# One decoder layer on eight cores: the inner blocks of a triangular inversion moved from TensorE to VectorE

## The diff under test

Levels 0 to 3 of the inversion go away. In their place, ScalarE copies the 32 x 32 diagonal blocks of `a_m` into `sig` (`a_twice`, each block once for each half), TensorE transposes them (two bursts of 64 products, `block_diagonals`), ScalarE copies the result into `lhs` (`blocks`), and VectorE solves all blocks at once by forward substitution: 31 steps of one product and one subtraction (`solved`). TensorE transposes the result back (64 products, `solved_back`); then the levels of 32 and 64 follow as before. The unit matrix that the substitution begins from is made on GpSimd. GpSimd's taps now wait for `solved` in place of `v_conv`.

Much else is put in another order: the values' convolution on VectorE comes earlier; the values' transposes (`value_tokens`) come right after pool_vg, and their scaling moves from VectorE to ScalarE; gate_a becomes the fill of the first chunks; gate_o stands ahead of proj_a in the weights' order; `mem_normed` moves from level 4 to the end of the chunk loop; the masking of `ws` moves to GpSimd; and the lent places are given out in another order, so that `rows` is first filled by unit 46 and not by unit 36.

```diff
-         ("gate_a", 8), ("proj_p", 4), ("proj_c", 4), ("proj_a", 4), ("gate_o", 8), ("proj_o", 4),
+         ("gate_a", 8), ("proj_p", 4), ("proj_c", 4), ("gate_o", 8), ("proj_a", 4), ("proj_o", 4),
...
-        (RING + 4 + end("gate_a", 6), end("xk", 4) - 1),
-        (RING + 1 + end("gate_a", 2), None),
-        (RING + 2 + end("gate_a", 4), None),
-        (RING + 3 + end("gate_a", 6), None),
-        (RING + 5 + end("proj_c"), None),
...
+        (RING + 1 + end("pool_vg"), end("xk", 4) - 1),
+        (RING + 2 + end("gate_c"), None),
+        (RING + 3 + end("gate_c"), None),
+        (RING + 4 + end("proj_c"), None),
+        (RING + 5 + end("proj_c"), None),
...
+        places = ([ring[:, n, :] for n in range(RING)] + [mem_buf[:, 1, :], buf[:, 0, :], buf[:, 6, :], buf[:, 4, :], rows[:, 8:8 + 2 * D]]
...
+            lent_free = [(unit_done, end("kv")), (s["v_t"], HEADS), (s["lv_t"], 2 * HEADS), (s["lv_p"], 2 * HEADS),
+                         (s["mem_ready"], 2), (s["s_mm"], 2 * (NC - 1)),
...
+            def block_diagonals(part):
+                for col in range(16 * part, 16 * part + 16):
+                    for q in range(4):
+                        at = slice(32 * q, 32 * q + 32)
+                        ins = t.matmul(ps[at, 4 + part, col % 16 * 32:(col % 16 + 1) * 32], a_twice[at, col, :], ident[at, at],
+                                       start=True, stop=True)
+                ins.then_inc(s["diag_t"], 1)
+            def solved_back():
+                pe.wait_ge(s["solved"], 1)
+                pe.wait_ge(s["v_tok"], HEADS)
+                for k in range(16):
+                    for q in range(4):
...
-            pool_vg(range(0, 4))
+            pool_vg(range(0, 2))
             with_history(0, a_tok).then_inc(s["branch_tr"], 1)
-            pool_vg(range(4, KT))
+            pe.wait_ge(s["a_diag"], HEADS)
+            block_diagonals(0)
+            pool_vg(range(2, 5))
+            block_diagonals(1)
+            pool_vg(range(5, KT))
+            value_tokens()
...
+            q_own()
+            q_history()
+            pool_sums()
+            u_dgate(range(0, KT))
+            gate_p([0, 1, 2])
+            pool_weights()
+            solved_back()
+            gate_p([3, 4])
+            level_products(0, 32)
...
             # gpsimd
             pool.wait_ge(s["a_feat"], 1)
-            pool.wait_ge(s["v_conv"], 2)
+            pool.wait_ge(s["solved"], 1)
...
             # scalar
+            for h in range(HEADS):
+                act.wait_ge(s["a_ready"], h + 1)
+                for q in range(4):
+                    at = slice(32 * q, 32 * q + 32)
+                    twice = a_twice[at].rearrange("p s (e m) -> p e m s", e=2)[:, :, 4 * h:4 * h + 4, :]
+                    ins = a.activation(twice, a_m[at, h, :, at].unsqueeze(1).to_broadcast([32, 2, NC, 32]), ACT.Copy)
+                ins.then_inc(s["a_diag"], 1)
+            for n in range(2):
+                act.wait_ge(s["diag_t"], n + 1)
+                copy(lhs[:, n, :], ps[:, 4 + n, :], "a_diag")
...
             # vector
+            dve.wait_ge(s["pool_made"], POOL_MADE["x_odd"])
+            for i in range(31):
+                if i % 16 == 0:
+                    dve.wait_ge(s["a_diag"], HEADS + i // 16 + 1)
+                n, w = 31 - i, i // 2 + 1
+                step = prod[:, 0:n * w].rearrange("p (r k) -> p r k", k=w)
+                done(v.tensor_tensor(step, blocks[:, i, i + 1:32].unsqueeze(2).to_broadcast([P, n, w]),
+                                     solved[:, i, 0:w].unsqueeze(1).to_broadcast([P, n, w]), ALU.mult))
+                ins = v.tensor_tensor(solved[:, i + 1:32, 0:w], solved[:, i + 1:32, 0:w], step, ALU.subtract)
+                done(ins) if i < 30 else ins.then_inc(s["solved"], 1)
+            dve.wait_ge(s["diag_t"], 3)
+            done(v.tensor_copy(x_c.rearrange("p h c t -> p (h c) t"), ps[:, 6, :].rearrange("p (t m) -> p m t", m=16)))
             v.transpose(buf[:, 4, HALF:D], buf[:, 4, 0:HALF]).then_inc(s["x0"], 1)
...
-            level(4, meanwhile=mem_normed)
...
+            a_layer_norm()
+
             done(v.tensor_tensor(q_std[up, 8:12], q_std[up, 4:8], q_std[up, 4:8], ALU.mult))
-            branch(2)
+            mem_normed()
```

More of the change, by code:

```diff
@@ L89 @@
 SPLITS = 3
+POOL_MADE = {name: n + 1 for n, name in enumerate("x_zero x_even x_odd y_zero ws".split())}
 NTH = {}
@@ L126 @@
 _at = 0
-for _name, _n in [("ident", P), ("tri", P), ("mask", P), ("causal", OWN), ("level0", 32), ("unit", 32), ("levels", 4 * 16),
+for _name, _n in [("ident", P), ("tri", P), ("mask", P), ("causal", OWN), ("parity", 2),
                   ("pool", 8 * OWN), ("fold", P)]:
@@ L683, in _, with quarters_back @@
                                            start=True, stop=True)
                     ins.then_inc(s["lv_p"], 1)
+            def quarters_back():
+                pe.wait_ge(s["x_q64"], 4)
+                for h in range(HEADS):
+                    pe.wait_ge(s["lv_y"], h + 1)
+                    for c in range(NC):
+                        ins = t.transpose(ps[0:64, 4 + h, c * 64:(c + 1) * 64], y_m[0:64, h, c, 0:64], ident[0:64, 0:64])
+                    ins.then_inc(s["x_q64_t"], 1)
+            q_own()
@@ new lines, in _ @@
+            q_history()
[6 more added lines that the diff above has]
+            level_products(0, 32)
+            gate_p([5, 6, 7])
+            q_features()
+            level_corrections(0, 32)
+            gate_c([0, 1, 2])
+            quarters_back()
+            mix()
+            gate_c([3])
+            level_products(1, 64)
+            gate_c([4, 5])
+            level_corrections(1, 64)
@@ L725, in _, with state_update @@
                         ins.then_inc(s["u_mm"], 1)
[L726 to L737 removed]
+            def state_update(c):
                 for h in range(HEADS):
@@ L1371, in level @@
-                if n < 32:
-                    for h in range(HEADS):
-                        dve.wait_ge(s["lv_y"], lv * 4 + h + 1)
-                        at = slice(h * P, (h + 1) * P)
-                        v.transpose(buf[:, 4, at], buf[:, 4, HALF + h * P:HALF + (h + 1) * P]).then_inc(s["lv_x"], 1)
+                    for first, second in halves_of(n):
+                        half = y_m[first, h, :, second]
+                        ins = v.tensor_tensor(half, half, ps[first, 4 + h, 256:256 + NC * n].rearrange("p (c t) -> p c t", c=NC),
+                                              ALU.subtract)
@@ L1450, in with_queries @@
                 done(v.tensor_scalar(q_std[up, 4:8], q_std[up, 4:8], float(P) ** -0.5, None, ALU.mult))
[L1452 to L1456 removed]
+            dve.wait_ge(s["vg_gelu"], 1)
+            layer_norm(0, vn[:, :], slice(0, P), 1)
+            level_masks(0, 32)
+            vg_normed()
+            dve.wait_ge(s["pool_made"], POOL_MADE["y_zero"])
+            level_done(0, 32)
+            q_conv((0, 1))
+            level_masks(1, 64)
+            q_conv((2, 3))
+            level_done(1, 64)
             def branch(i):
@@ L1529, in _ @@
             dve.wait_ge(s["c_ready"], 4)
+            branch(2)
             branch(3)
```

353 lines of the change are left out of this document (142 added, 211 removed).

## The program it belongs to

```python
a = jnp.where(strict, jnp.einsum('bnhid,bnhjd->bnhij', kb, k) * decay, 0.0)
sol = lax.linalg.triangular_solve(a + jnp.eye(C), rhs, left_side=True,
                                  lower=True, unit_diagonal=True)
u, w = sol[..., :Dv], sol[..., Dv:]
def step(state, xs):                      # one chunk after the other
    v_new = u_n - einsum('bhck,bhkv->bhcv', w_n, state)
    o_n = einsum(qd_n, state) + einsum(attn_n, v_new)
    state = state * exp(gl_n) + einsum('bhck,bhcv->bhkv', kd_n, v_new)
```

## Where the time went without the edit

| what | value |
|---|---|
| median of 2 runs | 372.81 us (372.36 to 373.26) |
| the profiled execution's own time | 373.96 us |
| span of its slowest core (core 3), which the rows show | 372.2 us |
| spans of the eight cores | 359.8 to 372.2 us |
| mean granted TensorE clock of core 3 | 0.893 |
| busy: TensorE, VectorE, ScalarE, GpSimd | 90%, 38%, 28%, 13% |
| DMA | 105.22 MB, mean 283 GB/s |

### Profiler output for the unedited kernel

How to read it: one execution, slowest core, us unless ns; L and a number is a source line. 1 busy time by engine, 2 the same in 40 slices (tenths; PEclk the granted TensorE clock), 3 DMA queues, 4 the chain that set the end, 5 groups by cost and what they waited for, 6 DMA issues and landing times.

```text
span 372.2 us, 6612 instructions; the slowest of 8 cores (359.8 to 372.2 us)
## 1 busy us (share of the span) xinstructions
PE 334.6 (90%) x2879; PEld 179.4 (48%) x2879; DVE 141.3 (38%) x330; ACT 105.7 (28%) x202; POOL 48.6 (13%) x67
## 2 busy tenths in 40 slices
PE   0899999999988979699999999998999999996664
PEld 0588888465564345355555553333855333331111
DVE  2676986365036865574155531111330100000002
ACT  4663290550322405363011124122331211210001
POOL 0000000010003998890000000000000000000000
PEclk9999999988867767657788888999999999999998
DMA  7999990899979966759999499999999999999991
GB/s 194 292 327 273 272 337 34 209 299 334 292 195 292 265 202 228 229 166 297 311 333 343 154 301 309 335 342 344 340 343 335 337 338 337 339 341 335 340 365 52
DMA packets 16014, 105.22 MB, mean 283 GB/s; under 512 B 1904, under 2 KB 2416, under 8 KB 3952
## 3 DMA queue, kind: packets, MB, share of 16 engines
q1 hardware_dynamic: 14832, 101.57, 84.6%
q10 hardware_dynamic: 1152, 3.22, 2.8%
HBM read 104.51 MB, written 0.26 MB: 282 GB/s over the span
## 4 chain that ended last, share of the span: by engine, by line
PE 80%; DMA 12%; issue 3%; DVE 2%; ACT 2%; SPq 0%; DVEq 0%; ACTq 0%
PE ps L362 34%; DMA late_ring<-wall 9%; PE ps L476 4%; PE ps L398 4%; PE ps L401 4%; PE ps L406 4%; PE ps L355 4%; PE ps L671 3%; DMA buf<-x_t 3%; PE ps L484 3%; PE ps L682 3%; PE ps L521 2%; PE ps L827 2%; PE ps L801 2%; PE ps L849 2%
## 5 line engine op out<-in xcount | busy, mean ns | idle before, releaser
L362 PE MATMUL ps<-ring,h_last 128*64 128x512 f32 x136 | 47.3, 804 | 0.2 <-issue 0.2
L398 PE MATMUL ps<-x_hi,w_hi 128*128 128x512 f32 x64 | 27.7, 433 | 9.5 <-ACT w_hi L928 8.9
L401 PE MATMUL ps<-x_lo,w_hi 128*128 128x512 f32 x64 | 27.0, 422 | 0.0
L918 POOL TENSOR_TENSOR tap_tmp<-a_feat,cols 128x256 f32<-128x256 f32 x31 | 21.2, 685 | 39.9 <-DVE buf L1230 37.5
L920 POOL TENSOR_TENSOR a_conv<-tap_tmp,a_conv 128x256 f32<-128x256 f32 x30 | 24.7, 825 | 2.4
L362 PE MATMUL ps<-ring,lhs 128*64 128x512 f32 x104 | 24.3, 605 | 0.4 <-DVE lhs L1542 0.4
L1535 DVE TENSOR_TENSOR resid<-resid,ps 128x256 f32<-128x256 f32 x6 | 2.3, 418 | 55.2 <-PE ps L362 55.2
L362 PEld LDWEIGHTS ps<-ring,h_last 128*64 128x64 f32 x136 | 11.8, 174 | 20.4 <-issue 19.9
L1230 DVE SCALAR_TENSOR_TENSOR buf<-buf,cols 128x509 f32<-128x509 f32 (+2 forms) x24 | 19.8, 823 | 0.8
L398 PEld LDWEIGHTS ps<-x_hi,w_hi 128*128 128x128 f32 x64 | 13.2, 206 | 13.7 <-ACT w_hi L928 9.6
L406 PE MATMUL ps<-x_hi,w_lo 128*128 128x512 f32 x64 | 16.0, 394 | 0.0
(11 more groups left out here) (294 smaller groups left out, 515.9 us busy)
## 6 DMA issues: line engine op xcount, KB each, us to landing
ring<-wall SPq DMA_DIRECT2D x58, 1024.0 KB, 14.2
buf<-wall SPq DMA_DIRECT2D x18, 1024.0 KB, 23.1
late_ring<-wall SPq DMA_DIRECT2D x9, 1024.0 KB, 22.9
rows<-wall SPq DMA_DIRECT2D x4, 1024.0 KB, 21.0
mem_buf<-wall SPq DMA_DIRECT2D x3, 1024.0 KB, 8.7
buf<-x_t SPq DMA_DIRECT2D x4, 512.0 KB, 10.6
ring<-wall SPq DMA_DIRECT2D x4, 512.0 KB, 18.9
rows<-rows_d ACTq DMA_DIRECT2D x1, 1088.0 KB, 14.4
```

The source lines that it names most:

```text
L362: ins = t.matmul(ps[e * 64:e * 64 + 64, bank, :], left, w[:, e * HALF:(e + 1) * HALF], start=first, stop=last)
L398: t.matmul(ps[:, n % HEADS, :], w, x_hi[:, k, :], start=k == 0, stop=False)
L401: t.matmul(ps[:, n % HEADS, :], w, x_lo[:, k, :], start=False, stop=False)
L918: g.tensor_tensor(tap_tmp[:, :, :], a_feat[:, :, at:at + OWN], w, ALU.mult).then_inc(pool_step, 1)
```

## Timing with the edit

New time over old: 0.960, so faster.

The changed kernel takes **357.18 us** (median of 11 runs, 354.78 to 366.75) beside 372.21 us for the kernel before on the same chip (10 runs): a ratio of **0.960, 95% interval 0.956 to 0.963**. On the chip of a later control run the ratio was 0.978 (0.967 to 0.988). The profiled execution took 358.77 us, 1.6 above the median.

A forecast was written before the change was run, and what follows sets the result against it. The prediction took the weight stream's end, set by unit 46's issue plus a constant, as the bound; TensorE's and VectorE's terms moved that issue from 211.0 to 202.4 us, giving 364.2 us, 8-in-10 range 356 to 374.5.

The forecast's parts named there:

- the stretch runs clean: Rival: no TensorE idle and clock 0.81 throughout the stretch before unit 46's issue; 356.5 us, chance 0.12.
- Idle and clock, 6.8 us put back: TensorE around the bursts: after removing 9.6 and 8 us, 3.2 of idle and 3.6 for clock falls return.
- the sum: TensorE's gains and losses from 83.0 us on, added up to unit 46's issue at 202.4 us, against 211.0.
- The end is unit 46's issue plus a constant: Weight stream: unit 46 is last to find it empty; its issue plus 163.0 us makes the profiled time.
- a DMA gap that is longest elsewhere: Sign of a wrong prediction: the longest weight-stream gap lies at a place other than `rows`.
- The low clock: TensorE before unit 46's issue: 27 us at clock 0.50 lose 10, about 8 of it on work that stays.
- Products, bursts, substitution: Levels 0 to 3 lose 12.6 us of products; three bursts add 5.7; VectorE's substitution takes 18.0, hidden.
- Cover "19 us": Substitution solved at 108.4, TensorE asking at about 127: 19 us in which it costs nothing.
- The norm that holds unit 46: `mem_normed`, moved late, frees `rows` for unit 46; VectorE's tail before it adds 6.1 us.
- The taps' delay at nothing: GpSimd's taps start at 108, end near 160, are asked for at about 187: no cost, 27 us of cover.
- The rule against the sum: Skill's rule that instruction-block crossings are mostly hidden, against reading TensorE's burst idles as instruction waits that shrink.
- The rival that the idles stay: All 8.5 us of TensorE idle and 8 of low clock remain instead of 6.8; 373.9 us, chance 0.11.

The follow-up runs named there:

- the controls: The changed kernel itself, timed again on two other chips beside follow-up runs: 358.08 and 358.7 us.
- run 5: Changed kernel with six unused bursts of 64 small products (32 x 32) put back on TensorE after the solution's return: 384.1 us.
- run 3: Changed kernel with TensorE's order altered: pool_vg slabs 2 and 3 moved ahead of the first burst, 4 and 5 between the bursts: 350.15 us.
- run 7: Changed kernel with only the first half of each of weight units 26 to 29 transferred, same engine work: 359.5 us.
- run 8: Changed kernel with TensorE's wait for ScalarE's diagonal-block copies filled by ten unused products of 128 x 512: 355.4 us.
- run 9: Changed kernel with the memory's norm done earlier on VectorE, behind the inversion's last subtraction: 355.8 us.
- run 1: Changed kernel with GpSimd's taps waiting for the second short convolution again, so that they run beside the substitution: 357.7 us.
- run 10: Changed kernel with both TensorE's pool_vg slabs reordered around its wait and the memory's norm done early: 348.73 us.
- run 4: Changed kernel with TensorE's pool_vg slabs reordered around its wait and the copies of heads 2 and 3 moved from ScalarE to VectorE: 349.35 us.

## Review

### Why the prediction came out as it did

The forecast was 364.2 us; the time lies 7.0 under it, inside the 8-in-10 range (356 to 374.5), 0.3 under the forecast's own (357.5; by its 6.8 either way 357.4), and within 0.7 of the rival "the stretch runs clean" (356.5). That nearness is luck: the rival has 0.81 throughout and no wait of TensorE, while the slowest core of the profile is at 1.00 behind a wait of 5.1 us. On the chips of the controls the gain is 8 to 9 us, beside a forecast of 8.6; that too is in part luck, as a term that came to nothing and a wait left out were of near the same size (6.8 and 5.1).

- **Idle and clock, 6.8 us put back: the step that failed.** From 103.7 to 211 us of the changed kernel no idle on issue above 0.2 us is left on any of the eight cores. I had scaled the idle by the number of bursts (3/8 of 8.5). Run 5 and run 3 show that it depends on how closely bursts follow one another: six with at most three slabs between them lose 12.6 us, the second of two with two slabs between them 0.6 to 2.3 (run 3), and with three slabs, as in the changed kernel, nothing. Of the 6.8, the 3.2 of idle were 0. The 3.6 for the clock went elsewhere: behind the bursts one fall of 3.4 us at most, but 0.50 for 3.4 or 6.8 us around the wait for ScalarE, where the first burst takes 1.93 us and the second 1.29. With the term at 0 the sum is 195.6 for a core at 0.81.
- **ScalarE's 16 copies ahead of the first burst, not in the sum: missed.** They take 0.64 us each, and TensorE waits 5.1 us for them; the burst starts 4.0 us later than my 87.8. With 195.6 this makes some 200; cores at 0.81 were measured at 196 to 197, and what took the last 3 to 4 us I did not trace to a term.
- **The end is unit 46's issue plus a constant: half of it held.** On cores at 0.81 unit 46 is the last that finds the stream empty; there its issue and 159 us make the span (355.9 - 197.0; before 372.2 - 211.0 = 161.2). On cores at 1.00 that point moved to units 18 and 19, of which the prediction did not speak, if by 2.5 us only (run 7); its sign of a wrong step ("a DMA gap that is longest elsewhere") is what the profile shows. The better variable is the landing.
- **The low clock: right that it costs, wrong on what remains.** The stretches at 0.50 from 103 to 211 us are gone or one of 3.4 us, but on the chips of the controls a core at 0.81 takes 8 us more than one at 1.00 in the changed kernel (7 in the one before), and there it mostly begins behind the new wait (runs 3 and 8). On the first chip it costs 1.5 us.
- **Products, bursts, substitution: right.** Bursts 1.9, 1.3 and 2.0 us (5.2; forecast 5.7). Substitution 18.0 us as forecast, 4 us late, hidden. Cover "19 us": 13.5, as it starts later. Taps over at 159.7, asked for at 177.7.
- **The norm that holds unit 46: right on cores at 0.81** (run 9: 4 us), without effect at 1.00.
- **The taps' delay at nothing: right for the time**, but VectorE's 15 us behind it were not priced.
- **The rule against the sum.** The Trainium skill (page "Runtime: NRT & Kernel Launch", section "Instruction fetch mechanics") says that crossing a block of instructions is mostly hidden. Where large products stand between, the trace agrees: 17 packets in the changed kernel, and no idle on issue. In run 5 it does not: four crossings cost 12.6 us. The rival that the idles stay (373.9) fell: they do come from instructions, and left with them.

What of the gain is whose, by runs: small products come with their idles, and run 5 prices both at 23 us for six bursts; 12.6 and 8.5 us of these went, some 5.2 of bursts and 5.1 of wait came. That leaves 10.8 us, and 8 to 9 were measured on the chips of the controls, 15 on the first. No run takes back the new order of gate_a, gate_o and the lent places, so their share is not shown. On the first chip, cores at the full clock end at 359.8 and 362.2 us in the one profile of the kernel before and at 351.3 with the change, some 10 less; low ones at 363.8 to 372.2 (median 367.7) and at 352.7, 15 less. So the chip gave more where the low clock, which cost 7 us before, cost 1.5 with the change. Why it sets in so late on that chip is open.

### What to carry to other kernels

Price a group of small products by the idle on issue behind it too, and keep large products between two groups. A wait of a few us of TensorE costs more than its length where the clock falls behind it: look first for work that can stand in it, as two slabs moved ahead gave 7 to 8 us here, most of it through the clock. And look at the cores one by one before naming the bound, since two cores of one execution can have different ones.

### What the runs showed of the hardware

- VectorE operations on two SBUF inputs last as long as the GpSimd operation beside them: 0.21 to 0.30 us alone by their size, from 45 to 136 numbers, and 0.65 to 0.78 whatever their size beside taps of 0.62 and 0.73 (run 1).
- 256 numbers on 32 partitions, scattered on writing: 0.64 us on ScalarE, 0.39 on VectorE.
- Around an idle of 5.1 us of TensorE the granted clock was 0.50 (1.2 GHz) for 3.4 or 6.8 us, then 1.00 (2.4 GHz), and on 18 of 64 cores, in pairs, 0.81 from 99 to 101 until near 260 us. With the idle at 1.7 us, in runs 3 and 10, none of 32 and of 48 cores was at the low clock, though TensorE was then busier (78.3 of 79.3 us from 103.7 to 183). In run 4, with no wait for the copies, 4 of 32 were.
